# Softmax denominators in an eight-core attention block: unmasked weights summed on VectorE before the matmul of ones

## What was changed

The unmasked weights of a query block are no longer multiplied by ones one by one. When the last score of the block has been listed, VectorE adds its two or three unmasked buffers into a further buffer of the same ring of seven, and the last value item waits for that sum and runs one pair of matmuls of ones on it. Masked key blocks keep their pair. A query block thus takes one buffer more from the ring.

```diff
+def freed_by(name):
+    return (name, ("ps",) + name[1:3]) if name and name[0] == "pv" else (name,)
...
-    def scores(self, l, qb, i, kb, mask):
+    def scores(self, l, qb, i, kb, mask, last):
...
         if mask is not None:
             out.append(Do("mask", ("mk",) + key, dict(pt=pt[0], mask=mask, ex=("ex",) + key)))
+        else:
+            self.plain[l, qb] = self.plain.get((l, qb), ()) + ((pt[0], ("ex",) + key),)
+        if last:
+            self.sums[l, qb], freed = self.pt.take(("pv",) + key)
+            out.append(Do("presum", ("ps", l, qb), dict(parts=self.plain[l, qb], to=self.sums[l, qb], freed=freed)))
         return out
...
                         for g in range(2):
-                            e.matmul(ps[HALF[g], p["outs"][0], :], vT[:, kb, HALF[g]], pt[:, g, :], start=i == 0, stop=i == p["n"] - 1)
-                        for g in range(2):
-                            mm = e.matmul(ps[HALF[g], p["sums"], :], ones[:, HALF[g]], pt[:, g, :], start=False, stop=i == p["n"] - 1)
+                            mm = e.matmul(ps[HALF[g], p["outs"][0], :], vT[:, kb, HALF[g]], pt[:, g, :], start=i == 0, stop=i == p["n"] - 1)
+                        if i == p["n"] - 1:
+                            pt = PT[p["total"]]
+                            for s, v in due("pe", ("ps",) + it.key[1:3]):
+                                e.wait_ge(s, v)
+                        if p["masked"] or i == p["n"] - 1:
+                            for g in range(2):
+                                mm = e.matmul(ps[HALF[g], p["sums"], :], ones[:, HALF[g]], pt[:, g, :], start=False, stop=i == p["n"] - 1)
                         mm.then_inc(*done("pe_value", it.key))
...
-                        for s, v in due("act", it.key, p["pt"][1]):
+                        for s, v in due("act", it.key, *freed_by(p["pt"][1])):
                             e.wait_ge(s, v)
...
+                    elif it.what == "presum":
+                        x, (a, b) = PT[p["to"]], p["parts"][-2:]
+                        for s, v in due("dve", *freed_by(p["freed"]), a[1], b[1]):
+                            e.wait_ge(s, v)
+                        q = e.tensor_tensor(x, PT[a[0]], PT[b[0]], ALU.add)
+                        for i, c in enumerate(p["parts"][:-2]):
+                            q.then_inc(*done("dve_presum", ("ps0",) + it.key[1:] + (i,)))
+                            for s, v in due("dve", ("ps0",) + it.key[1:] + (i,), c[1]):
+                                e.wait_ge(s, v)
+                            q = e.tensor_tensor(x, x, PT[c[0]], ALU.add)
+                        q.then_inc(*done("dve_presum", it.key))
```

More of the change, by code:

```diff
@@ L561, in step @@
                 out.append(Do("value", ("pv",) + key, dict(l=l, kb=kb, pt=self.weights[key], p=("ex" if mask is None else "mk",) + key, i=i, n=len(kbs),
-                                                           sums=sums[0], outs=outs)))
+                                                           masked=mask is not None, total=self.sums.get((l, qb)), sums=sums[0], outs=outs)))
             if hi >= 5:
@@ L572, in streams @@
         last = l == DEPTH - 1
-        self.weights = {}
+        self.weights, self.plain, self.sums = {}, {}, {}
         end = ("o", f, 1, 7, ffn_tiles(f, 1)[-1][0], 0)
@@ L599, in streams @@
             blocks.append((qb, kbs))
-        e = [sinks] + [lambda qb=qb, j=j, kb=kb, mask=mask: self.scores(l, qb, j, kb, mask) for qb, kbs in blocks for j, (kb, mask) in enumerate(kbs)]
+        e = [sinks] + [lambda qb=qb, j=j, kb=kb, mask=mask, n=len(kbs): self.scores(l, qb, j, kb, mask, j == n - 1) for qb, kbs in blocks for j, (kb, mask) in enumerate(kbs)]
         v = [x for qb, kbs in blocks for x in self.values(l, qb, kbs)]
```

## The program it belongs to

```python
# s_loc: scores on 3 blocks of 128 keys (previous, own, next; |distance| <= 128), s_ctx: on 256 context keys
s_loc = jnp.where(valid[None, :, None, None], s_loc, NEG_INF)
p = jax.nn.softmax(jnp.concatenate([s_loc, s_ctx, s_sink], axis=-1), axis=-1)
p_loc = p[..., :3 * BLOCK].astype(v.dtype)
p_ctx = p[..., 3 * BLOCK:3 * BLOCK + L].astype(v.dtype)
o = jnp.einsum("bnhgqk,bnkhd->bnqhgd", p_loc, vb) + jnp.einsum("bnhgqm,bmhd->bnqhgd", p_ctx, vc)
# context queries (layer 0 only): softmax over the 256 context keys and the sink
```

## Baseline

| | us |
|---|---|
| median of 3 runs | 2705.89 (2701.84 to 3084.86) |
| profiled execution, its time | 2702.91 |
| its span on the slowest core | 2701.4 (cores 2688.3 to 2701.4) |
| TensorE matmul busy | 2606.6 (96%) |
| VectorE busy | 1273.3 (47%) |
| ScalarE busy | 920.0 (34%) |
| GpSimd busy | 339.0 (13%) |
| chain that ended last, TensorE's share | 89% |

### Its profile

The page is one execution under the profiler, slowest core; times in us unless marked ns, Lnnn a source line. Parts: engine busy times, 40 slices in busy tenths (PEclk is TensorE's granted clock), DMA queues, the critical chain, the costliest instruction groups (busy, mean ns, idle before and its releaser), DMA issues.

```text
span 2701.4 us, 43103 instructions; the slowest of 8 cores (2688.3 to 2701.4 us)
## 1 busy us (share of the span) xinstructions
PE 2606.6 (96%) x15377; PEld 1397.6 (52%) x15377; DVE 1273.3 (47%) x2255; ACT 920.0 (34%) x1513; POOL 339.0 (13%) x500
## 2 busy tenths in 40 slices
PE   4899999999999999999999999999989999999998
PEld 1455555555443455556655555556554334445656
DVE  3356437637755478437742223322366552133324
ACT  3322321134768411332132113211347662133222
POOL 1011001113420012001100000000024200000000
PEclk9999999999999999999999999999999999999999
DMA  9486458861030289358934342444620304444566
GB/s 188 112 127 96 69 95 119 114 99 35 25 60 1 48 131 142 66 85 128 132 60 70 58 72 48 68 71 74 101 45 18 59 1 70 78 73 77 110 127 138
DMA packets 75415, 222.12 MB, mean 82 GB/s; under 512 B 8644, under 2 KB 18372, under 8 KB 74056
## 3 DMA queue, kind: packets, MB, share of 16 engines
q0 software_dynamic: 62784, 195.78, 45.9%
q1 hardware_dynamic: 12424, 23.59, 2.7%
HBM read 401.47 MB, written 8.39 MB: 152 GB/s over the span
## 4 chain that ended last, share of the span: by engine, by line
PE 89%; DMA 3%; DVE 3%; issue 2%; ACT 2%; POOL 1%; DVEq 0%; ACTq 0%; POOLq 0%; SPq 0%
PE ps L895 50%; PE ps L902 25%; PE ps L1008 2%; PE ps L1010 2%; PE ps L936 2%; PE ps L978 2%; DMA arena<-wmod 2%; PE ps L944 1%; PE ps L991 1%; PE ps L993 1%; DVE arena L1120 1%; ACT arena L1042 1%; PE ps L926 1%; DVE arena L1115 0%; DMA arena<-wo 0%
## 5 line engine op out<-in xcount | busy, mean ns | idle before, releaser
L895 PE MATMUL ps<-arena 128*128 128x512 bf16 (+2 forms) x7968 | 1398.7, 339 | 15.6 <-DMA arena<-wab 8.7
L895 PEld LDWEIGHTS ps<-arena 128*128 128x128 bf16 x7968 | 781.5, 98 | 631.1 <-issue 28.1
L902 PE MATMUL ps<-arena 128*128 128x512 bf16 (+3 forms) x4070 | 710.4, 337 | 2.0 <-DMA arena<-wo 2.0
L1095 DVE TENSOR_TENSOR arena<-arena,ps 128x512 bf16<-128x512 f32 (+2 forms) x506 | 294.5, 583 | 796.2 <-PE ps L895 719.0
L1019 ACT ACTIVATE arena<-ps 128x512 f32<-128x512 f32 (+2 forms) x506 | 258.7, 513 | 1066.6 <-PE ps L895 986.0
L902 PEld LDWEIGHTS ps<-arena 128*128 128x128 bf16 x4070 | 396.7, 98 | 311.9 <-issue 4.5
L1108 DVE SCALAR_TENSOR_TENSOR arena<-ps,arena 128x512 f32<-128x512 f32 (+3 forms) x281 | 174.8, 629 | 414.8 <-PE ps L902 390.5
L1144 DVE SCALAR_TENSOR_TENSOR arena<-arena 128x1024 bf16<-128x1024 bf16 x256 | 306.7, 1219 | 1.6 <-DMA arena<-wmodT 1.5
L1042 ACT ACTIVATE arena<-arena 128x512 bf16<-128x512 f32 (+3 forms) x296 | 192.1, 703 | 226.7 <-DVE arena L1120 204.0
L1025 ACT ACTIVATE arena<-arena 128x512 f32<-128x512 f32 (+3 forms) x312 | 165.7, 551 | 258.9 <-DVE arena L1115 174.3
L1235 POOL DMA_DIRECT2D arena<-wab x176 | 93.9, 536 | 1100.4 <-PE ps L895 1000.9
(11 more groups left out here) (71 smaller groups left out, 1004.1 us busy)
## 6 DMA issues: line engine op xcount, KB each, us to landing
arena<-wab POOLq DMA_DIRECT2D x176, 512.0 KB, 7.5
arena<-wo POOLq DMA_DIRECT2D x69, 704.0 KB, 7.9
arena<-wmodT POOLq DMA_DIRECT2D x128, 256.0 KB, 6.1
arena<-xT SPq DMA_DIRECT2D x2, 2560.0 KB, 22.4
outT<-arena SPq DMA_DIRECT2D x20, 256.0 KB, 2.3
arena<-xT POOLq DMA_DIRECT2D x2, 2048.0 KB, 30.4
arena<-wmod POOLq DMA_DIRECT2D x8, 512.0 KB, 27.3
arena<-cB SPq DMA_DIRECT2D x8, 512.0 KB, 5.8
```

The lines of the kernel that those rows point to most:

```text
L895: mm = e.matmul(ps[:, b, 0:it.n], wab_s[it.slot][:, a, k, :], nT["f%d" % ti][:, k, 0:it.n], start=k == 0, stop=k == 7)
L902: mm = e.matmul(ps[:, it.bank[0], 0:it.n], wo_s[it.slot][:, j, :], gT[ti][:, j, it.lo:it.lo + it.n], start=j == 0, stop=j == NJ - 1)
L1095: e.tensor_tensor(gT[ti][:, j, 0:it.n], tmp[it.tmp[0]][:, 0:it.n], ps[:, it.banks[1][0], 0:it.n], ALU.mult).then_inc(*done("dve_gate", ("g ...
```

## Expected

The prediction took TensorE to bound both attention stages. From 2704 us it took 14.6 us for removed pairs and added 9 us for waits (35 blocks x 0.25), giving about 2698 us, range 2685 to 2718.

## On the chip

New time over old: 1.0098, so slower.

The changed kernel takes 2731.8 us (median of 4 runs, 2728.86 to 2854.37) against 2705.35 us: ratio 1.0098, 95% interval 1.0076 to 1.0121. It is about 26 us slower.

A forecast was written before the change was run, and what follows sets the result against it.

The forecast's parts named there:

- The saving: Attention stages: 68 fewer pairs of matmuls of ones at 0.215 us each take at most 14.6 us off TensorE.
- a pair costs one pitch and not two: Pairs of ones on TensorE: halves write different partitions, pairs start 0.215 us apart, so saving is half what matmul count suggests.
- the price of the added work: VectorE, both attention stages: 68 additions, 47 us, not charged themselves; only two effects of them, 9 us in the middle.
- a wait at the last value: TensorE at each of 35 query blocks: last value some 1.5 us further behind the last exponential, 0 to 0.5 us wait.
- late bank releases with the tighter ring: Additions delay VectorE work that frees PSUM banks, and a sixth buffer tightens the ring of seven: 0 to 0.3 us a block.
- only removed matmuls or new waits in TensorE's order move the time: Both attention stages: TensorE busy 77.73 of 80 us and all 80 in the two stretches read, so nothing else counts.
- The strongest way to slower: Additions waiting in VectorE's order cost TensorE 2 us on each of 35 blocks, 70 us, ending at 2759; over 2% slower 0.04.

## Review

### Why the prediction was wrong

The forecast was 2698 us, in a range of 2685 to 2718 us; measured were 2731.8 us, outside it and on the other side of no change.

The saving was mis-sized a little. 68 pairs of 64-column matmuls at 0.215 us from pair to pair were to give 14.6 us at most, and the sum took all of it; with the pairs dropped and nothing else the kernel gained 10.3 us (ratio 0.9962), and its two mixing stages 10.1 us. That the two halves of a pair run at the same time, so that a pair costs one pitch and not two, held: eight matmuls over all 128 columns of the array, in 1.90 us, start no closer together than the pairs, some 0.22 us apart. The Trainium skill says in "TensorEngine Tiling (Array Packing)", Key Properties, that tiles operate independently and can run matmuls in parallel; the trace agrees, with 0.215 us per pair at a listed 0.38 us for each matmul.

The step that failed is the price of the added work: that 47 us of additions would run in "two stages where VectorE has over 40% free", so that they matter only through a wait at the last value (0 to 0.5 us per query block) and through late bank releases with the tighter ring (0 to 0.3 us per block). Its sum charged only the first of these two, at 35 x 0.25 = 9 us, and the second at nothing; with the middle of both it would have come to some 2703 us, still far off. The free share was read in the stretches after the projections. In the parts with projections, where VectorE also rotates queries and keys and copies projections out of PSUM, it was busy for 70% and 71% already, and its list is in order. There a longer list means later copies and later bank releases, and TensorE waits for them. The forecast held that only removed matmuls or new waits in TensorE's order move the time; in the event waits that were there already grew. With the additions' length alone in layer 1, TensorE's waits for copies and rotations grew from 5.1 to 10.0 us on core 1.

The main cause is the additions' length in VectorE's order. Cutting them to 8 of 512 columns, with every buffer and wait kept, took the kernel from 1.0098 to 1.0024 of the time before, and the two mixing stages 20.0 us down. Of these some 3 us were TensorE waiting for the sum at the last value (0.1 us per block, within the forecast); 17.1 us were length, 13.1 of them in the parts with projections. In layer 1 additions of zeros in buffers of their own, with no waits from the fourth query block on and nobody waiting for them, cost 8.8 us, 7.9 us of it in the part with projections.

The rest of the loss are two waits. Taking a sixth buffer per block from the ring of seven, with nothing in it, cost 7.7 us: exponentials waited 22.4 us for older blocks' buffers, against 1.6 us before. The place of the additions in VectorE's order, where they stand until the last exponential is done or a buffer is free, cost another 7.7 us, measured with short additions and so with what is left of their length (168 against 693 ns). The sum of the steps is the result: -10.1 + 7.7 + 7.7 + 20.0 = +25.3 us in the two stages, where the whole kernel lost 26 us. The steps were taken in one order; in layer 1 the ring was worth 3.1 us when added first and 5.0 us when taken away last, so the split between ring and length is good to a few us. The second effect, late releases and ring together, was thus about 0.9 us per block (7.7 + 7.7 + 17.1 over 35 blocks), not 0 to 0.3.

TensorE's clock made it dearer. At the median of the eight cores its idle time in the stages is 52.9 us with the change and 25.6 us with the pairs dropped alone, its busy time 457.1 and 450.8 us for the same matmuls. So some 6 us are longer matmuls. On core 1, where this is worst, they are 12.1 us (462.9 against 450.7), at a granted clock of 0.95 to 0.98 of full speed in the four parts against 0.97 to 0.99 with the pairs dropped alone. After an idle time of 2.57 us eight projection matmuls took 3.22 us in place of 1.90 us. The granted clock was 0.56 there. The forecast had no such term.

The strongest way to slower that the prediction named, additions that stand in VectorE's order and hold up masks and bank releases at 2 us a block, had the right place and half of the mechanism; the measured price, ring included, is about 1 us a block, and more of it is length than standing.

### What to carry to other kernels

Free time of an engine is read in the stretch where its results release the bottleneck, not in the stretch that holds most of the removed work: here 42% of VectorE was free in the stretches read after the projections and 30% among them, and two thirds of the loss (17 of 25 us) lay among them. Work moved from TensorE to an engine with an in-order list can cost TensorE much of its length where that list also frees PSUM banks: in layer 1, 14.6 us more of VectorE's time cost 9.5 us among the projections, and 11.3 us more cost 1.0 us behind them (core 1). Before such a change, look at what stands behind the new instruction, and try it with the instruction cut to a few columns, which separates most of the length from the waits in one run. A buffer added per step to a ring that just fits is a change of its own; it cost 7.7 us here with nothing written to it.

### What the runs showed of the hardware

An addition of 128x1024 bf16 has a median of 693 ns but takes up to 1753 ns while GpSimd works. Timeline of the kernel after, core 1, GpSimd's second half of a rotation and an addition that starts inside it:

```profile
709.66 1.53 POOL L1306 TENSOR_TENSOR arena<-arena 128x512 bf16<-128x512 f32 x1
...
710.59 1.16 DVE L1209 TENSOR_TENSOR arena<-arena 128x1024 bf16<-128x1024 bf16 x1
```

The addition takes 1.16 us and ends 0.56 us after GpSimd's instruction; without GpSimd beside it, it takes 0.69 us. The longest, 1.75 us at 742.76, lies beside an instruction of GpSimd from 742.43 to 743.96. The Trainium skill says in "SBUF — State Buffer", Who interferes with whom, that a VectorE instruction with two SBUF inputs contends with a GpSimd instruction that reads SBUF. The trace agrees as far as lengths go: among the projections of layer 1, where GpSimd is busy for 56.49 of 135.10 us, the two additions of a block average 940 and 1196 ns on core 1, and after the projections of layer 0, where GpSimd is busy for 7.12 of 125.00 us, they take 0.69 us each. So the 47 us of additions were 55.5 us on that core.
